# VectorE's table of experts moved behind the one-hot tables in the routing step of a mixture-of-experts layer

## The diff under test

The five lines that compare the tiles' numbers with the experts' ends, count them into `etab_f` and write `etab` are moved down VectorE's program: from ahead of the row numbers to behind `one_p`, and ahead of `inv_i`. No instruction is added, left out or resized, and the other engines' programs are unchanged.

```diff
                 TT(ends[:, 0, :], f_base[:], kept[:], ALU.add)
                 after(chained(TT(ends[:, 1, :], h_base[:], chunks[:], ALU.add)))
-                for i, (c0, c1) in enumerate(((0, N_FULL), (N_FULL, N_FULL + N_HALF))):
-                    ins = TT(ecmp[:, c0:c1, :], con["iota_t"][:, c0:c1].unsqueeze(2).to_broadcast([P, c1 - c0, N_EXP]),
-                             ends[:, i, :].unsqueeze(1).to_broadcast([P, c1 - c0, N_EXP]), ALU.is_ge)
-                after(chained(ins))
-                after(chained(RED(etab_f[:], ecmp[:], AX.X, ALU.add)))
-                TS(etab[:], etab_f[:, 0:N_FULL], float(N_EXP - 1), None, ALU.min).then_inc(etab_ready.sem, 1)
                 after(chained(TS(kept[:], kept[:], float(P), None, ALU.mult)))
...
                     TT(one_p[:, js, :], con["iota"].unsqueeze(1).to_broadcast([P, NT, P]),
                        in_tile[:, j, :].unsqueeze(2).to_broadcast([P, NT, P]), ALU.is_equal).then_inc(one_ready.sem, 1)
+                for i, (c0, c1) in enumerate(((0, N_FULL), (N_FULL, N_FULL + N_HALF))):
+                    ins = TT(ecmp[:, c0:c1, :], con["iota_t"][:, c0:c1].unsqueeze(2).to_broadcast([P, c1 - c0, N_EXP]),
+                             ends[:, i, :].unsqueeze(1).to_broadcast([P, c1 - c0, N_EXP]), ALU.is_ge)
+                after(chained(ins))
+                after(chained(RED(etab_f[:], ecmp[:], AX.X, ALU.add)))
+                TS(etab[:], etab_f[:, 0:N_FULL], float(N_EXP - 1), None, ALU.min).then_inc(etab_ready.sem, 1)
                 dve.wait_ge(inv_done.sem, inv_done.at(l, 0))
                 TS(inv_i[:], ps[:, 4, 0:MOE_TILES], float(NT * P), None, ALU.add).then_inc(inv_ready.sem, 1)
```

## What the kernel has to compute

```python
def moe(h, w_router, b_router, w_gate, w_up, w_down):
    scores = jax.nn.sigmoid((h @ w_router).astype(jnp.float32))
    sel = scores + b_router.astype(jnp.float32)
    grp = sel.reshape(sel.shape[:-1] + (N_GROUPS, EXPERTS_PER_GROUP))
    grp_score = lax.top_k(grp, 2)[0].sum(-1)
    best = jnp.argmax(grp_score, axis=-1)
    in_group = (jnp.arange(N_EXPERTS) // EXPERTS_PER_GROUP) == best[..., None]
    _, idx = lax.top_k(jnp.where(in_group, sel, -jnp.inf), TOP_K)
    w = jnp.take_along_axis(scores, idx, axis=-1)
    w = w / jnp.sum(w, axis=-1, keepdims=True)
    combine = jnp.sum(jax.nn.one_hot(idx, N_EXPERTS, dtype=jnp.float32) * w[..., None], axis=-2)
    ...
    for e in range(N_EXPERTS):
        hid = jax.nn.silu(h @ w_gate[e]) * (h @ w_up[e])
        out = out + combine[..., e:e + 1] * (hid @ w_down[e])
    return out
```

## Baseline

| | before |
|---|---|
| time, median of 3 runs | 1691.99 us (1690.03 to 1693.8) |
| time of the profiled execution | 1694.58 us |
| its span | 1692.8 us |
| PE busy | 1582.7 us (93%) |
| DVE busy | 761.1 us (45%) |
| ACT busy | 610.1 us (36%) |
| POOL busy | 261.4 us (15%) |
| moved by DMA | 327.02 MB, mean 193 GB/s |

### Its profile

How to read it: one execution, slowest core, us unless ns; L and a number is a source line. 1 busy time by engine, 2 the same in 40 slices (tenths; PEclk the granted TensorE clock), 3 DMA queues, 4 the chain that set the end, 5 groups by cost and what they waited for, 6 DMA issues and landing times.

```text
span 1692.8 us, 21083 instructions
## 1 busy us (share of the span) xinstructions
PE 1582.7 (93%) x7988; PEld 1072.5 (63%) x7988; DVE 761.1 (45%) x1579; ACT 610.1 (36%) x1239; POOL 261.4 (15%) x325
## 2 busy tenths in 40 slices
PE   4999999999999989999779999999999998999992
PEld 2677777777787843444357777777777777544440
DVE  2576664445554640100275666643564656111014
ACT  4544554445522311221353455524454222112120
POOL 1000000011100014343100010000111000444420
PEclk9999999999999989999989999999999999999996
DMA  8541215534457279879435512353446241998735
GB/s 337 212 143 57 69 40 203 169 112 151 136 201 272 83 305 410 321 305 411 183 150 189 193 39 75 119 186 119 123 155 222 92 168 71 401 390 342 256 110 206
DMA packets 90644, 327.02 MB, mean 193 GB/s; under 512 B 20768, under 2 KB 20832, under 8 KB 87856
## 3 DMA queue, kind: packets, MB, share of 16 engines
q1 hardware_dynamic: 50832, 185.10, 30.1%
q0 software_dynamic: 39568, 137.96, 21.9%
q10 hardware_dynamic: 144, 2.62, 0.4%
HBM read 345.98 MB, written 42.11 MB: 229 GB/s over the span
## 4 chain that ended last, share of the span: by engine, by line
PE 85%; DVE 5%; DMA 5%; ACT 2%; SPq 1%; issue 1%; POOLq 0%; ACTq 0%; DVEq 0%
PE ps L1792 15%; PE ps L1794 14%; PE ps L1793 14%; PE ps L2128 7%; PE ps L2119 7%; PE ps L1784 5%; PE ps L2143 4%; PE ps L2151 3%; PE ps L1944 2%; PE ps L1926 2%; PE ps L1751 2%; DMA raw<-w_gu 2%; PE ps L2105 2%; PE ps L2004 2%; PE ps L1978 1%
## 5 line engine op out<-in xcount | busy, mean ns | idle before, releaser
L1792 PE MATMUL ps<-hi,hT_hi 128*128 128x512 f32 x960 | 394.4, 411 | 6.1 <-ACT o_a L1042 3.0
L1794 PE MATMUL ps<-hi,hT_lo 128*128 128x512 f32 x960 | 378.0, 394 | 0.0
L1793 PE MATMUL ps<-lo,hT_hi 128*128 128x512 f32 x960 | 377.7, 393 | 0.0
L1792 PEld LDWEIGHTS ps<-hi,hT_hi 128*128 128x128 f32 x960 | 182.7, 190 | 64.5 <-issue 20.0
L1794 PEld LDWEIGHTS ps<-hi,hT_lo 128*128 128x128 f32 x960 | 182.2, 190 | 40.5
L1793 PEld LDWEIGHTS ps<-lo,hT_hi 128*128 128x128 f32 x960 | 183.1, 191 | 32.8
L838 ACT ACTIVATE hi<-raw 128x1024 fp32r<-128x1024 f32 x106 | 108.6, 1055 | 137.8 <-DMA raw<-w_stream 137.7
L1167 DVE TENSOR_TENSOR lo<-raw,hi 128x1024 fp32r<-128x1024 f32 x106 | 127.6, 1221 | 63.8 <-ACT hi L838 63.5
L2128 PE MATMUL ps<-raw,xT 128*128 128x512 f32 x320 | 142.0, 594 | 3.5 <-DMA raw<-w_gu 3.5
L1675 DVE TENSOR_TENSOR hid<-ps,silu_g 128x256 f32<-128x256 f32 x36 | 15.3, 425 | 257.3 <-ACT silu_g L1123 167.7
L2119 PE MATMUL ps<-gu_b,xT 128*64 128x512 f32 x256 | 113.3, 595 | 0.0
(11 more groups left out here) (294 smaller groups left out, 2507.5 us busy)
## 6 DMA issues: line engine op xcount, KB each, us to landing
raw<-w_stream SPq DMA_DIRECT2D x112, 512.0 KB
raw<-w_gu SPq DMA_DIRECT2D x80, 512.0 KB
raw_m<-w_stream SPq DMA_DIRECT2D x68, 512.0 KB, 5.5
raw<-w_dn SPq DMA_DIRECT2D x40, 512.0 KB
bias_na<-na_bias POOLq DMA_DIRECT2D x32, 384.0 KB, 3.3
sg<-sg_d POOLq DMA_DIRECT2D x8, 1280.0 KB, 9.0
y<-ye_d SPq DMA_DIRECT2D x20, 512.0 KB, 7.7
raw_p<-w_stream SPq DMA_DIRECT2D x16, 512.0 KB, 16.1
```

The source lines that it names most:

```text
L1792: pe.matmul(out, w_hi, m_hi, start=first, stop=False)
L1793: pe.matmul(out, w_hi, m_lo, start=False, stop=False)
L1794: return pe.matmul(out, w_lo, m_hi, start=False, stop=last)
```

## A guess before measuring

The prediction took the start of the experts' part as bound first by VectorE's routing chain, then by DMA: 1692 + 2 x 5 = 1702 us, less about 1 us, gives 1701 us, range 1696 to 1708 us.

## Timing with the edit

The kernel now needs 0.97% more time.

| | before | after |
|---|---|---|
| time, median | 1691.24 us (4 runs, 1690.03 to 1693.8) | 1709.16 us (4 runs, 1707.11 to 1711.13) |
| ratio, with its 95% interval | | 1.0097 [1.0078, 1.0116] |
| time of the profiled execution | 1694.58 us | 1709.71 us |
| its span | 1692.8 us | 1707.8 us |
| PE busy | 1582.7 us | 1586.0 us |

The account below looks back on a forecast made before the run.

Parts of the forecast that it names:

- The request comes about 5.4 us later: Start of the experts' part: the table comes at 1439.7 in place of 1434.3, so first weights are requested about 5.4 us later.
- The row numbers, and with them the gather of rows, gain just 0.4 us: On VectorE, the table stands between one_p and inv_i, where only 0.40 us was idle; inv_i and gather gain 0.4 us a layer.
- TensorE's wait for full tile 1 takes the delay on, and nothing later gives it back: The chain runs through full tile 1's weights, then TensorE without a gap; that wait ends about 5 us later.
- The sum of bytes ahead of that wait is the same: Ahead of TensorE's wait for full tile 1: bytes unchanged, so it ends 5.4 - 0.4, about 5 us, later for each layer.
- Idle time of the DMA engines ahead of that wait isn't recovered: Before full tile 1's weights: DMA engines are full at 403 GB/s after the first request, so earlier idle time stays lost.
- About 1 us less, over both layers, for the half-full stretch at the start: DMA at the start of the experts' part: about 1 us taken off 1702 us for a half-full stretch.
- The way to the other side: Gather lands 2 to 3 us sooner, full tile 1 is requested sooner, pair weights take the delay: about 1688 us; faster 0.05.

## Review

### Why the prediction was right about the way and short in the size

The changed kernel took 1709.16 us against 1691.24 us, ratio 1.0097 [1.0078, 1.0116]. The prediction said slower, 1701 us, with a range up to 1708 us: the way was right, the size too small by 8 us, and the time lies 1.2 us above the range.

The experts' work goes through tiles of 128 rows: full tile 0, full tile 1 (one expert each), then the first pair tile (two experts). SyncE's queue brings the weights of the full tiles, GpSimd's queue the gathered rows and the weights of the pair tiles.

**The main cause: the first weights are requested 5.4 us later in each layer, and the DMA engines, idle in that time and full after it, bring the weights of full tile 1 about 8 us later, which TensorE waits for.** With the old order on VectorE and SyncE alone made to wait for the row numbers, the kernel took 1.0121 [1.0098, 1.0144] of the time before, at least as much as with the whole change (1.0097 and, in a second set of runs, 1.0083). The loss arises between the first use of the router's counts and the first pair tile, 8.2 us in layer 0 and 8.6 us in layer 1.

Point by point:

- *The request comes about 5.4 us later.* Right: 5.43 us in layer 1 (11.43 against 6.00 us behind the first use of the counts).
- *The row numbers, and with them the gather of rows, gain just 0.4 us, since the table takes the place of a short idle time of VectorE.* Right for the row numbers: 0.50 us. But the gather of tile 0's rows, which now starts beside the weights, took 7.25 us and not 5.98 us in layer 1, so the rows landed 0.8 us later, not sooner, and tile 1's weights were requested 0.8 us later.
- *TensorE's wait for full tile 1 takes the delay on, and nothing later gives it back.* Right. TensorE waited 7.3 us in one piece for those weights in layer 1 and 0.85 us in the kernel before, and from the first pair tile of layer 1 to the end the two kernels take 220.6 and 220.5 us.
- *The sum of bytes ahead of that wait is the same, so it ends 5.4 - 0.4 = 5 us later in each layer.* This is the step that failed; the term measured 8.2 and 8.6 us. The bytes moved ahead of that wait aren't the same, since there are two queues. The DMA engines serve SyncE's queue and GpSimd's by turns, and TensorE waits for SyncE's. When tile 1's weights were asked for, SyncE's queue was 1.22 MB behind (1.93 MB moved and not 3.15 MB), and from there on it moved 3.54 MB in 23.1 us, 153 GB/s of the 421 GB/s in all. 1.22 MB at 153 GB/s are 8.0 us, an estimate worked out behind the result. Counted the other way, in layer 0 up to the landing of tile 1's last gate and up unit: before, 6.9 MB of SyncE's queue and 6.2 MB of GpSimd's had moved; with the change and 30 dummy matmuls ahead of tile 1, 7.2 MB and 7.6 MB. The extra 1.6 MB, 1.4 MB of them in GpSimd's queue, are 1.6 / 0.42 = 4 us of the full rate; the other 4 of the 8.2 us are the late start, the only part that the prediction counted. With the 4 MB of the first pair tile taken out of the way (requested behind tile 1's weights), TensorE didn't wait for tile 1, which shows that those bytes were what its weights shared the engines with.
- *Idle time of the DMA engines ahead of that wait isn't recovered.* Only in part: with the table behind the row numbers the weights left as late as in the changed kernel, and still half of the loss came back.
- *About 1 us less, over both layers, for the half-full stretch at the start.* It is too small to be told apart here: up to the last gate and up unit of tile 1 in layer 0 the late start cost 4 us if counted in missing bytes at the full rate, and 5 us by the busy share of the engines (0.89 of 38.7 us before, 0.80 of 46.9 us with the change and the dummy matmuls).
- *The way to the other side: the gather lands 2 to 3 us sooner, as no weights are ahead of it.* It didn't; the weights were beside it, requested within 0.3 us of it. With the table moved one step further, behind the row numbers, the gather was requested 1.2 to 1.5 us ahead of the weights, the rows did land 2.8 us sooner in layer 0 than in the kernel before, and the kernel took 1702.66 us, ratio 1.0044 [1.0027, 1.006]: about half of the loss came back. So the weights' late request is enough for the loss, and how much of it stays also depends on the gather's lead. That the rest of the loss is the weights' late request is likely, but no run shows it.

A cause that the trace suggested and a run ruled out: behind its 7.3 us wait TensorE worked at the lower of its two clocks (1.2 GHz), and tile 1 took 9.86 us in place of 7.1 us. With 30 dummy matmuls in the wait the granted clock stayed at 1.00, and the kernel took 1.0079 [1.0061, 1.0096] against 1.0083 [1.0064, 1.0101] for the changed kernel beside it. The weights landed 2.5 us apart, so a faster TensorE only waited in four pieces; the first pair tile began 51.61 us behind the first use of the counts, against 51.67 us.

A remedy that didn't work in the form tried: with the 4 MB of the first pair tile requested only when tile 1's gate and up weights had landed, tile 1 didn't wait, but the pair tile waited 8.0 us in layer 1, and the kernel took 1.0089 [1.0071, 1.0107] of the time before. In this order the bytes that weren't moved early were missed by the next tile. A shorter delay wasn't tried, and the gather's lead above shows that the order of the bytes can win some of the time back.

### What to carry to other kernels

Where a stage begins with idle DMA engines and then keeps them full, as here, the first request of weights can start the critical path, even if its data are wanted late: find the instruction that releases it and put nothing ahead of it that can wait. To size a delay, don't divide all bytes by the full rate; take the queue that the waiting engine depends on, how many MB it is behind when the wanted transfer is requested, and the rate that this queue had beside the others (here this sum came out at 8.0 us for a measured 8.6 us; it has been tried on this kernel alone). And the low clock behind the wait cost no time here, since the data of the next instructions weren't there yet: look at what paces them before a low clock is put into the sum.

### What the runs showed of the hardware

While both DMA queues have work they take turns by packet, not by bytes. The DMA view of the kernel after, from 0.6 us behind the request of tile 1's weights, 1455.9 to 1479 us, has (packets, MB, share of 16 engines):

```profile
q0 software_dynamic: 973, 6.17, 63.7%
q1 hardware_dynamic: 971, 3.54, 37.8%
```

Packets are the profile's packet records. 973 stand against 971, but 6.17 MB against 3.54 MB, since a packet of the pair tiles' gate and up weights carries more. The kernel with the 30 dummy matmuls has 1148 packets against 1153 in layer 0, from 622.5 to 649.3 us, and 7.00 MB against 4.20 MB. In the 1.1 us from 1447.9 to 1449 us of the kernel before, when GpSimd's queue ran alone with these weights, it was 0.41 MB in 27 packets, 15 KB each; a packet of SyncE's weights is 3.54 MB / 971 = 3.6 KB. The Trainium skill says in "DMA: Bandwidth & Descriptors", section "Queues, rings and completion order", that each engine goes round the queues it has work for, packet by packet; the trace agrees with that rule, 973 to 971. So the queue with the larger packets gets the larger share of a full DMA system, here a busy share of 63.7% against 37.8%, whichever data are needed first.
